# One core, a mixer block and 32 experts: reordering the last expert block, the layer norm's sums and the first two weight reloads

### What does this kernel compute?

```python
def token_mixer(h, ...):
    z = h @ w_in                                   # split into conv, q, k, v, g, gates
    u = causal_depthwise_conv(a * sigmoid(b), dw_w, dw_b)
    u = silu(layernorm(u, ln_w, ln_b))             # over the 1024 channels
    y_conv = u @ w_conv_out + b_conv_out
    y_ret = (silu(z_g) * groupnorm(chunkwise_retention(q, k, v))) @ w_ret_out
    merged = sigmoid(g_a) * y_conv + sigmoid(g_b) * y_ret
    return merged @ w_mix_out
def expert_block(xb, e):
    h_gate, h_up = split(xb @ w_gate_up[e] + b_gate_up[e])
    h_gate, h_up = minimum(h_gate, 7), clip(h_up, -7, 7)
    act = h_gate * sigmoid(1.702 * h_gate) * (h_up + 1)
    return act @ w_down[e] + b_down[e]
h = h + token_mixer(rmsnorm(h))
h = h + segment_sum(expert_block(rows) * gate)     # residual
out = rmsnorm(h)
```

### What was edited?

Four edits. In the last block, the residual and the scatter of the block before stand ahead of gate/up. The two reduces of the layer norm become three adds each (8 groups to 4, to 2, to 1). The third sum is issued inside return step 2, after its third quarter, and VectorE applies it ahead of the last low part and the gating of that step. The first two units (1 MB each) of the first place group that is loaded again are loaded apart, each once its own use is counted, where one load of 2 MB waited for both.

```diff
...
@@ -408,7 +410,12 @@
 
             fours = 3 * FIXED + 1
             trips = (fours - 8) // 12
-            for i in range(4, 7):
+            for n in range(2):
+                sp.wait_ge(w_used, 1 + n)
+                sp.dma_start(place_at(n), expert_src(1, w_gu, 1)[:, n * 2 * D:(n + 1) * 2 * D]).then_inc(first_in[n], 16)
+            sp.wait_ge(w_used, 4)
+            pair_of_four(4, 0, 1)
+            for i in range(5, 7):
                 for half in range(2):
                     sp.wait_ge(w_used, used(i - 4) - 2 + 2 * half)
                     pair_of_four(i, 0, half)
@@ -638,13 +645,13 @@
                             ins.then_inc(m_used, 1)
                         elif i == 0:
                             ins.then_inc(r_used, 1)
+                        if r == 2 and i == 1 and c == 0:
+                            pe.wait_ge(lnd_done, 1)
+                            pe.matmul(pb[:, 4, 0:REAL], ones[:, :], lnd, start=True, stop=True).then_inc(sum3, 1)
                 if r == 0:
                     all_channels(5, 1, sum1)
                 if r == 1:
                     all_channels(6, 2, sum2)
-                if r == 2:
-                    pe.wait_ge(lnd_done, 1)
-                    pe.matmul(pb[:, 4, 0:REAL], ones[:, :], lnd, start=True, stop=True).then_inc(sum3, 1)
             for i in range(UC):
                 u, f = LCONV + i, CONV0 + i
                 full, free = bank_sems(f)
@@ -742,7 +749,13 @@
 
                 def at(n):
                     i, part = 3 * j + 1 + n // 4, n % 4
-                    pe.wait_ge(e_in[i % 4], 48 * g + (16 if i < 3 else 32 if i == 3 else 16 * (i // 4 + 2)))
+                    if i % 4 == 0:
+                        if i == 4 and part < 2 and isinstance(g, int):
+                            pe.wait_ge(first_in[part], 16)
+                        else:
+                            pe.wait_ge(e_in[0], 48 * g + 16 * (i // 4 + 1))
+                    else:
+                        pe.wait_ge(e_in[i % 4], 48 * g + (16 if i < 3 else 32 if i == 3 else 16 * (i // 4 + 2)))
                     return place_at(4 * (i % 4) + part)
                 return at
 
@@ -852,15 +865,21 @@
             last = pe.value_load(nblocks[0:1, 1:2], min_val=NE - 1, max_val=MAXB - 2)
 
             def first_half(b, at, more, first=False):
+                if not more:
+                    add_residual()
+                    pe.wait_ge(hotT_rdy, b + 1)
+                    pe.wait_ge(y_rdy, b + 1)
+                    scatter().then_inc(scat_done, 1)
                 hidden(1, at, 0, b + 1, 2 * b + 1)
                 if more:
                     pe.wait_ge(hot_rdy, 2 * b + 4)
                     if first:
                         pe.wait_ge(xr_rdy, 4)
                     gather()
-                pe.wait_ge(hotT_rdy, b + 1)
-                pe.wait_ge(y_rdy, b + 1)
-                scatter(start=first).then_inc(scat_done, 1)
+                if more:
+                    pe.wait_ge(hotT_rdy, b + 1)
+                    pe.wait_ge(y_rdy, b + 1)
+                    scatter(start=first).then_inc(scat_done, 1)
                 pe.wait_ge(min_rdy, 2 * b + 2)
                 pe.wait_ge(clip_rdy, 2 * b + 2)
                 pe.wait_ge(gh_rdy, 2 * b + 2)
@@ -869,8 +888,6 @@
                     pe.wait_ge(xt_rdy, b + 2)
                 turn_act(0, 2 * b + 1)
                 down_bias()
-                if not more:
-                    add_residual()
 
             def second_half(b, at, n0):
                 pe.wait_ge(at_rdy, 2 * b + 1)
@@ -1370,11 +1387,19 @@
                     low(u, 0)
                     low(u, 1)
 
+            def add_channels(src, tmp, n):
+
+                dve.tensor_tensor(tmp[:, 0:4, :], src[:, 0:4, :], src[:, 4:8, :], ALU.add).then_inc(csum_step, 1)
+                dve.wait_ge(csum_step, 2 * n - 1)
+                dve.tensor_tensor(tmp[:, 4:6, :], tmp[:, 0:2, :], tmp[:, 2:4, :], ALU.add).then_inc(csum_step, 1)
+                dve.wait_ge(csum_step, 2 * n)
+                dve.tensor_tensor(csum, tmp[:, 4, :], tmp[:, 5, :], ALU.add).then_inc(csum_done, 1)
+
             convolve(IN_RET, 8 * TAPS)
             dve.wait_ge(conv_step, 8 * TAPS)
             low(LRET + 2, 0)
             low(LRET + 2, 1)
-            dve.tensor_reduce(csum, cv[:, :, :].rearrange("p k n -> p n k"), AX_X, ALU.add).then_inc(csum_done, 1)
+            add_channels(cv, sq, 1)
             low(LRET + 3, 0)
             low(LRET + 3, 1)
             gated_ret(0)
@@ -1385,7 +1410,7 @@
                 dve.scalar_tensor_tensor(out=part, in0=m, scalar=-1.0 / D, in1=part, op0=ALU.mult,
                                          op1=ALU.add).then_inc(xc_done, 1)
             dve.wait_ge(lsq_done, 1)
-            dve.tensor_reduce(csum, sq.rearrange("p k n -> p n k"), AX_X, ALU.add).then_inc(csum_done, 1)
+            add_channels(sq, sq, 2)
             ret_lows(1)
             gated_ret(1)
             dve.wait_ge(sum2, 1)
@@ -1398,12 +1423,15 @@
             dve.wait_ge(lnp_done, 1)
             dve.tensor_tensor(lnd, stat[:, 18:20].rearrange("p (t o) -> p t o", o=1).to_broadcast([P, TT, P]), diag,
                               ALU.mult).then_inc(lnd_done, 1)
-            ret_lows(2)
-            gated_ret(2)
+            low(LRET + 6, 0)
+            low(LRET + 6, 1)
+            low(LRET + 7, 0)
             dve.wait_ge(sum3, 1)
             for c in range(2):
                 part = cv[:, c * KC // 2:(c + 1) * KC // 2, :]
                 dve.tensor_tensor(part, part, pb[:, 4:5, 0:REAL].to_broadcast([P, KC // 2, REAL]), ALU.mult).then_inc(lnx_done, 1)
+            low(LRET + 7, 1)
+            gated_ret(2)
             for c in range(2):
                 part = slice(c * KC // 2, (c + 1) * KC // 2)
                 dve.wait_ge(cvhi_done, c + 1)
```

More of the change, by code:

```diff
@@ L226, in build_block @@
         e_in = [sem(f"e_in{s}") for s in range(PLACES // 4)]
+        first_in = [sem(f"first_in{i}") for i in range(2)]
         end_in = [sem(f"end_in{i}") for i in range(2)]
@@ L248, in build_block @@
         yt_done, rt_done = sem("yt_done"), sem("rt_done")
-        sum1, sum2, sum3, csum_done = sem("sum1"), sem("sum2"), sem("sum3"), sem("csum_done")
+        sum1, sum2, sum3, csum_step, csum_done = (
+            sem(n) for n in ("sum1", "sum2", "sum3", "csum_step", "csum_done"))
         xc_done, lsq_done, lnv_done, lnp_done, lnd_done, lnx_done, ln_done = (
```

### What did one profiled run look like?

The page is one execution under the profiler, slowest core; times in us unless marked ns, Lnnn a source line. Parts: engine busy times, 40 slices in busy tenths (PEclk is TensorE's granted clock), DMA queues, the critical chain, the costliest instruction groups (busy, mean ns, idle before and its releaser), DMA issues.

```text
span 1330.3 us, 21206 instructions
## 1 busy us (share of the span) xinstructions
PE 1266.0 (95%) x8585; PEld 715.7 (54%) x8585; DVE 576.9 (43%) x1105; ACT 291.5 (22%) x504; POOL 14.3 (1%) x33
## 2 busy tenths in 40 slices
PE   8999999999999999998999999899999989999987
PEld 8998899899984334333343333333333333333332
DVE  5897899888646323232223222222322222232321
ACT  5443343444542111111011001101100110110111
POOL 1000000000000000000000000000000000000000
PEclk9999999999999999999999999999999999999999
DMA  9743343456688999999999999999999999999994
GB/s 325 228 160 126 126 158 129 156 183 201 222 346 323 420 430 430 434 427 434 431 431 434 431 435 431 430 435 431 435 430 430 435 432 433 430 431 427 429 427 179
DMA packets 77741, 467.48 MB, mean 351 GB/s; under 512 B 4359, under 2 KB 62263, under 8 KB 63271
## 3 DMA queue, kind: packets, MB, share of 16 engines
q1 hardware_dynamic: 77312, 466.79, 85.6%
q10 hardware_dynamic: 391, 0.16, 0.0%
HBM read 465.89 MB, written 1.05 MB: 351 GB/s over the span
## 4 chain that ended last, share of the span: by engine, by line
PE 59%; DMA 35%; DVE 3%; ACT 1%; issue 1%; DVEq 0%; ACTq 0%; SPq 0%
PE pb L783 17%; DMA late_w<-in_w_gate_up 10%; DMA work<-in_w_gate_up 9%; DMA work<-in_w_down 9%; PE pb L810 9%; PE pb L547 6%; PE pb L549 6%; PE pb L548 6%; DMA split_w<-in_w_gate_up 2%; PE pb L840 2%; DMA split_w<-in_w_down 2%; DMA late_w<-in_w_down 2%; PE pb L706 2%; PE pb L737 2%; PE pb L802 1%; PE pb L512 1%
## 5 line engine op out<-in xcount | busy, mean ns | idle before, releaser
L1612 DVE TENSOR_SCALAR work<-pb 64x512 f32<-64x512 f32 x64 | 43.7, 683 | 525.5 <-PE pb L790 524.3
L783 PE MATMUL pb<-work,ubuf 128*64 128x512 f32 x992 | 218.6, 593 | 19.3 <-DMA work<-in_w_gate_up 19.3
L547 PE MATMUL pb<-parts,whi 128*128 128x256 f32 (+1 forms) x640 | 185.1, 289 | 0.7 <-DVE parts L1186 0.7
L549 PE MATMUL pb<-parts,wlo 128*128 128x256 f32 (+1 forms) x640 | 182.5, 285 | 0.0
L548 PE MATMUL pb<-parts,whi 128*128 128x256 f32 (+1 forms) x640 | 182.3, 285 | 0.0
L783 PEld LDWEIGHTS pb<-work,ubuf 128*64 128x64 f32 x992 | 73.7, 137 | 151.0 <-issue 150.8
L783 PE MATMUL pb<-late_w,ubuf 128*64 128x512 f32 x576 | 129.4, 601 | 15.4 <-DMA late_w<-in_w_gate_up 15.4
L1175 DVE TENSOR_TENSOR wlo<-work,whi 128x1024 fp32r<-128x1024 f32 x104 | 126.2, 1221 | 37.6 <-ACT whi L944 37.3
L944 ACT ACTIVATE whi<-work 128x1024 fp32r<-128x1024 f32 x104 | 109.3, 1057 | 131.2 <-PE pb L549 107.1
L810 PE MATMUL pb<-work,ubuf 128*64 128x512 f32 x576 | 131.1, 597 | 2.1 <-DMA work<-in_w_down 2.1
L547 PEld LDWEIGHTS pb<-parts,whi 128*128 128x128 f32 x640 | 120.8, 189 | 3.8 <-issue 3.4
(11 more groups left out here) (242 smaller groups left out, 1312.0 us busy)
## 6 DMA issues: line engine op xcount, KB each, us to landing
work<-in_w_gate_up SPq DMA_DIRECT2D x28, 4096.0 KB, 30.8
split_w<-in_w_gate_up SPq DMA_DIRECT2D x14, 4096.0 KB, 30.8
late_w<-in_w_gate_up SPq DMA_DIRECT2D x13, 4096.0 KB, 30.7
work<-in_w_down SPq DMA_DIRECT2D x12, 4096.0 KB, 29.0
work<-in_w_in SPq DMA_DIRECT2D x40, 1024.0 KB, 5.2
late_w<-in_w_down SPq DMA_DIRECT2D x7, 4096.0 KB, 29.0
split_w<-in_w_down SPq DMA_DIRECT2D x7, 4096.0 KB, 29.0
work<-in_w_down SPq DMA_DIRECT2D x11, 2048.0 KB, 21.4
```

Source lines behind the costliest of these rows:

```text
L547: pe.matmul(o, wh, xh, start=first, stop=False)
L549: ins = pe.matmul(o, wl, xh, start=False, stop=last)
L783: ins = pe.matmul(pb[u * SLOTS:(u + 1) * SLOTS, bank, :], xT[:, 2 * i + k, :], w[:, k, u * HID:(u + 1) * HID], start=(i == 0 and k == 0), ...
L1612: dve.tensor_scalar(hg, pb[0:SLOTS, 4 + s, :], LIMIT, None, ALU.min).then_inc(min_rdy, 1)
```

### How fast was the old version?

| what | value |
|---|---|
| median time (lowest, highest) | 1332.41 us (1330.39, 1332.46) |
| profiled execution: time, span | 1332.12 us, 1330.3 us |
| TensorE, VectorE, ScalarE busy | 95%, 43%, 22% of the span |
| transfers from 454 us to 480 us | engines full, 431 to 432 GB/s |
| VectorE, one reduce over eight groups (two in all) | 3.83 and 3.94 us |
| VectorE, adds: 1024 elements, 512 elements, two of 256 | 1.22, 0.68 and 0.75 us |
| ScalarE, eight SiLU pieces after the third sum | 4.04 us |
| TensorE, a quarter of a return step (24 matmuls) | 2.9 us |

### Did it help?

Change in run time: -0.29%.

The changed kernel takes 1327.5 us (median of 12 runs, 1325.31 to 1331.86); the kernel before 1332.1 us (12 runs, 1330.23 to 1334.24). The ratio is 0.9971, 95% interval 0.996 to 0.9982: faster by 3.9 us, between 2.4 and 5.3. The profiled execution took 1327.68 us, its span is 1325.9 us where that of before was 1330.3.

A forecast was written before the change was run, and what follows sets the result against it. From about 450 us on the weight stream was taken to bound the kernel. Savings of 2.0 + 0.2 + 1.7 = 3.9 us, taken as 3.6 for losses to other waits, gave 1328.8 us, range 1326.8 to 1330.8.

The forecast's parts named there:

- The mixer: Layer norm ahead of the stream: tree sums and an earlier third sum cover two TensorE waits of 1.1 us, counted 2.0 us.
- The units apart: Weight stream: restarts about 1.8 us sooner after its pause but is held up again at 440 to 444 us, counted 0.2 us.
- The last block: Gate/up ends about 2.6 us later, 5.6 us go away behind it; down at about 1310.5 instead of 1312.33, 1.7 us.
- 1 us had been forecast: Last block: down waits about 1 us for ScalarE, which does sigmoid and gates before the turned activations.
- The opposite case: Last block: activation's chain keeps down 6.9 us after gate/up; block 2.6 us longer, eats the front's 2.2 us, about 1332.8 us.

### Why was the prediction right, and which term was too small?

The main cause: the change takes 5.25 us off TensorE's path, 3.46 us in the mixer (from the first return matmul to the first expert matmul 112.29 us became 108.83) and 1.79 us in the last block (from the last down matmul of the block before to the end, 35.37 us became 33.58), while its third part, loading the first two reloaded 1 MB units of weights apart, is worth nothing that can be measured by itself (1.0003, 0.9992 to 1.0014). The runs put the gain at 3.9 us in the first series (2.4 to 5.3) and 4.9 us in the second (3.2 to 6.7; ratio 0.9963, 0.995 to 0.9976); both intervals hold the stages' sum.

- **The mixer was forecast at 2.0 us: the mechanism held, the size was off.** TensorE's waits for the layer norm's first channel sum and for the first weights of the convolution's projection both went, one through each edit: from the first return matmul to the first expert matmul it was 112.29 us before, with the sums as trees alone 110.78 us, with the third sum inside the return step as well 109.45 us. The step that failed is the count of a wait. I took 1.1 us each from the list of waits, and counted 2.0 us for both. But from the last matmul ahead of each wait to the next matmul it was 1.36 us (304.19 to 305.55) and 1.40 us (340.91 to 342.31), where two matmuls that don't wait start 0.12 us apart: 1.24 and 1.28 us lost. With two small gains at the other sums, 2.8 us (49.31 to 46.55 us up to the projection). The Trainium skill, "Perfetto Trace Analysis", section "Tensor Engine Instruction (MATMUL, LD_WEIGHTS)", says that the end of a matmul in the profile is an estimate worked out from its size and the delay of SBUF. This trace agrees: a matmul is listed at 0.28 us and the next starts 0.12 us later, so an idle time counted from such an end is short.
- **0.6 to 0.7 us more came from the convolution's projection, which I had not foreseen.** Once under way, its matmuls start 121.1 ns apart in the kernel before and in the five kernels that have only some of the edits, and 117.8 ns apart in the changed kernel, both times that it was profiled. That is the pace of the first return step in every kernel, 117.9 ns. With the layer norm's edits but without the units apart it stays at 121.1, and the same with the units apart alone. A kernel with these two but without the last block's edit was not run, and what in the program sets the pace stays open.
- **The units apart were forecast at 0.2 us and measured none**, because with this edit alone the stream restarted 1.7 us sooner, but then had to wait until TensorE had used the same place: the load that was issued at 440 us in the kernel before went out 35.3 us after the first expert matmul in both kernels.
- **The last block was forecast at 1.7 us and measured 1.8**, by the path that was named. Residual and scatter, put ahead of gate/up, moved gate/up's end by 3.0 us against the block before (its bias started 10.02 us and now starts 12.99 us behind the last down matmul), and what stood between gate/up's bias and down shrank from 7.34 to 2.56 us, at the end of which TensorE waits 0.85 us for ScalarE's turned activations; 1 us had been forecast. The opposite case, down still 6.9 us behind gate/up, would have needed the activation's chain to be that long. It is 2.6 us.
- **What hid part of the gain, and where luck comes in.** Every part but the last is passed on to the end only through the weight stream, and the stream's length differs between executions: 889.7 to 890.2 us in seven profiles, 892.08 us in one of the changed kernel. There the bytes still ran 4.6 to 5.0 us ahead of those of the kernel before, but a load reports its landing in 16 counts, and there the last of them came 2.2 us behind the last but one; a load has landed only with the last. More still differs ahead of the return steps, which begin between 291.3 and 295.3 us in the eight profiles, by how often the granted clock had fallen until then. So the range for the time had to be wide. That the forecast's parts add up to 3.9 us, the very gain of the first series, is partly luck: on TensorE's path they came to 5.25 us, 1.5 more in the mixer, 0.2 less for the units and 0.1 more in the last block. The profiled execution lost 2.4 us of that in the stream; what the others lost is not shown.

### What carries over to other kernels?

Where a wait of TensorE stands between matmuls in a profile, measure it from start to start against the pace of the matmuls around them and not from the listed idle time. Ahead of a stream that fills the transfer engines, a saved microsecond counts if the whole stream moves with it, as the mixer's did (the stream kept its 889.7 to 890.2 us), and a sooner restart counts nothing if the next load waits for the same use as before. At the end, work that needs no weights belongs in the wait for the last weights, even where it is longer than that wait, as long as it comes off the path behind it.

### What had not been expected of the hardware

The clock: in the profile of the kernel before the granted clock fell from its upper level, 2.4 GHz, to 1.2 GHz for 3.4 us at 153 us. TensorE had been busy for all of the 50 us ahead of 150 us. The window from 150 to 160 us shows a mean of 0.83 of the full clock, and the return steps began 1.56 us later than in the profile after. The stretch itself cost 1.69 us: between the same two matmuls ahead of it and behind it, TensorE took 51.50 us before (126.02 to 177.52) and 49.81 us after (126.15 to 175.96).

Other profiles have such stretches elsewhere, and where they fall moves the start of the return steps by 4.0 us, nearly what the change is worth. Without one ahead of the return steps (both profiles of the changed kernel, and the trees alone) these begin at 291.3 to 291.4 us. With one of 6.8 us at 12 us (the last block's edit alone, and the change with the units as one load) they begin at 293.4 to 293.5 us. With that one and a second of 3.4 us (the units apart alone, and the layer norm's edits alone) they begin at 295.0 and 295.3 us. Where they fall into the stretch that waits for weights, the stream does not get longer: it took 889.69 us with one at 747 us in the kernel before, and 890.12 us with three in the change with the units as one load. This is why stages from start to start, and not single times, show what each edit is worth. The times without a profile follow the clock too: of the 12 runs of the changed kernel in the first series, the seven of up to 1327.68 us show a mean granted clock of 0.995 to 0.997, the five from 1328.91 us on one of 0.989 to 0.992.

The landings: the 16 counts with which a load reports itself come apart, and stay apart for hundreds of microseconds. First to last count, and last but one to last, of loads at some places of the stream, read from the semaphore events of the traces:

```
kernel                     time of landing us   first to last us   last but one to last us
before                     426.26               0.59               0.11
before                     541.54               1.88               0.07
before                     834.48               3.40               0.09
the change, first profile  426.13               1.93               0.40
the change, first profile  470.89               4.11               2.18
the change, first profile  841.53               5.65               2.21
```

The Trainium skill, "DMA: Bandwidth & Descriptors", section "Why a DMA increments its semaphore by 16 and not by 1", says that up to 16 engines finish a load independently and that only the full count means that all data has landed. The trace agrees: in its first profile the changed kernel's bytes ran 4.6 to 5.0 us ahead of those of before to the end of the stream, its landings only 2.6 us. From 440 us on the spread grows by 1.0 to 1.5 us at a time, each time at a landing that follows a packet of 16 KB on the queue that the page of the profile lists as instructions (at 446 us, at 462 us, and at 602 and 614 us in the first profile of the change; at 604 us before, where the spread went from 2.0 to 3.3). Most of these packets leave it as it was, the six from 477 to 577 us among them; from 618 to 1200 us, where no such packet starts, it stays between 5.6 and 5.7 us. That these packets hold an engine up, and that one engine served more than one of them in that profile, is argued and was not shown, since the trace does not name the engine of a packet. In the change run again the spread was 3.6 us and the span 1323.5 us.
